# A three-layer model on one core: first weight unit in halves, position tables from long rows, odd mixer with q and k first

**Profiler page.** One profiled execution on the slowest core, in us unless ns is written; L12 is line 12 of the kernel. 1 busy time (PEld: TensorE's weight loads), 2 busy tenths in 40 slices (PEclk: granted clock), 3 DMA queues, 4 the chain that ended last, 5 costly groups with the idle time before them and its releaser, 6 DMA issues.

```text
span 1490.9 us, 22956 instructions
## 1 busy us (share of the span) xinstructions
PE 1386.3 (93%) x9133; PEld 1268.8 (85%) x9133; DVE 934.4 (63%) x1285; ACT 656.8 (44%) x846; POOL 203.4 (14%) x201
## 2 busy tenths in 40 slices
PE   5999999899799999999989999999979888899996
PEld 5999987678799999999888879999968876799995
DVE  4655566775556566555646656555687747776767
ACT  4444353654434454434535445343436433255452
POOL 0200004018797000000011000000021300000000
PEclk8999999999999999999989899999989979899998
DMA  6755543139756546555444135565632323455551
GB/s 202 232 195 183 183 141 113 57 63 199 205 184 196 177 155 204 191 177 195 137 146 142 57 127 182 185 195 174 194 109 92 115 69 106 149 188 189 185 186 40
DMA packets 165573, 231.83 MB, mean 155 GB/s; under 512 B 4867, under 2 KB 134082, under 8 KB 165392
## 3 DMA queue, kind: packets, MB, share of 16 engines
q1 hardware_dynamic: 161792, 221.33, 45.9%
q0 software_dynamic: 3728, 9.79, 3.7%
HBM read 230.05 MB, written 1.05 MB: 155 GB/s over the span
## 4 chain that ended last, share of the span: by engine, by line
PE 82%; DVE 9%; ACT 4%; issue 2%; DMA 2%; POOL 0%; ACTq 0%; DVEq 0%; SPq 0%; POOLq 0%
PE ps L313 26%; PE ps L314 25%; PE ps L315 25%; DVE w_lo L281 2%; DMA raw<-in_ffn_w_gate_dram 2%; PE ps L1035 1%; ACT w_hi L273 1%; PE ps L1862 1%; PE ps L463 1%; ACT h_hi L482 1%; ACT p_sb L1108 1%; PE ps L348 0%; PE ps L1661 0%; DVE x_tok L1365 0%; PE ps L349 0%
## 5 line engine op out<-in xcount | busy, mean ns | idle before, releaser
L281 DVE TENSOR_TENSOR w_lo<-raw,w_hi 128x2048 fp32r<-128x2048 f32 x209 | 484.7, 2322 | 183.5 <-ACT w_hi L273 183.4
L313 PE MATMUL ps<-h_hi,w_hi 128*128 128x256 f32 x1952 | 560.6, 287 | 14.9 <-DVE w_lo L281 7.5
L314 PE MATMUL ps<-h_hi,w_lo 128*128 128x256 f32 x1952 | 558.2, 286 | 0.0
L315 PE MATMUL ps<-h_lo,w_hi 128*128 128x256 f32 x1952 | 557.8, 286 | 0.0
L273 ACT ACTIVATE w_hi<-raw 128x2048 fp32r<-128x2048 f32 x209 | 398.5, 1911 | 294.9 <-PE ps L315 267.1
L313 PEld LDWEIGHTS ps<-h_hi,w_hi 128*128 128x128 f32 x1952 | 380.6, 195 | 20.0 <-DVE w_lo L281 7.9
L314 PEld LDWEIGHTS ps<-h_hi,w_lo 128*128 128x128 f32 x1952 | 380.9, 195 | 1.7
L315 PEld LDWEIGHTS ps<-h_lo,w_hi 128*128 128x128 f32 x1952 | 380.5, 195 | 0.0
L313 PE MATMUL ps<-w_hi,gu_hi 128*128 128x512 f32 x400 | 156.2, 391 | 0.0
L314 PE MATMUL ps<-w_hi,gu_lo 128*128 128x512 f32 x400 | 156.2, 391 | 0.0
L315 PE MATMUL ps<-w_lo,gu_hi 128*128 128x512 f32 x400 | 155.6, 389 | 0.0
(11 more groups left out here) (282 smaller groups left out, 1511.7 us busy)
## 6 DMA issues: line engine op xcount, KB each, us to landing
raw<-in_ffn_w_gate_dram SPq DMA_DIRECT2D x44, 1024.0 KB, 5.3
raw<-in_ffn_w_up_dram SPq DMA_DIRECT2D x44, 1024.0 KB, 5.4
raw<-in_ffn_w_down_dram SPq DMA_DIRECT2D x44, 1024.0 KB, 4.9
raw<-in_w_up_dram SPq DMA_DIRECT2D x22, 1024.0 KB, 5.1
raw<-in_w_in_dram SPq DMA_DIRECT2D x14, 1024.0 KB, 5.3
raw<-in_odd_w_qkv_dram SPq DMA_DIRECT2D x12, 1024.0 KB, 5.2
raw<-in_w_down_dram SPq DMA_DIRECT2D x11, 1024.0 KB, 4.9
raw<-in_even_w_in_dram SPq DMA_DIRECT2D x6, 1024.0 KB, 5.1
```

The costliest lines, as they stand in the source:

```text
L281: dve.tensor_tensor(w_lo[slot][:, :], raw[slot][:, :], w_hi[slot][:, :].bitcast(F32), ALU.subtract).then_inc(w_lo_ready, 1)
L313: mm(o, ahi, bhi, start=first, stop=False)
L314: mm(o, alo, bhi, start=False, stop=False)
L315: return mm(o, ahi, blo, start=False, stop=last)
```

**Timings so far.**

| | us |
|---|---|
| median of 3 executions | 1495.47 (1494.93 to 1496.1) |
| the profiled execution's own time | 1492.75 |
| its span | 1490.9 |
| TensorE busy in it | 1386.3 (93%) |
| VectorE, ScalarE, GpSimd busy | 934.4, 656.8, 203.4 |
| mean granted TensorE clock | 0.957 |

**Reference program.**

```python
h = rms_norm(x, ffn1_norm[layer])
x = x + 0.5 * swiglu(h, ffn1_w_gate[layer], ffn1_w_up[layer], ffn1_w_down[layer])   # D_FF = 2816
h = rms_norm(x, mix_norm[layer])
# layer 0: even_mixer (global heads and windowed heads); layer 1: odd_mixer
...
def odd_mixer(h, w_qkv, rel_bias, w_out, rows):                # 16 heads of 64, rows = 4
    q, k, v = jnp.split(h @ w_qkv, 3, axis=-1)
    ...
    return neighbourhood_attention(q, k, v, rel_bias, rows) @ w_out

# neighbourhood_attention, for each row r of 64 columns:
bias = rel_bias[:, row_bias_idx[:, None, None], col_bias_idx[None, :, :]]     # from 16 x 15 x 31
s = jnp.einsum('bchd,bacwhd->bhcaw', q_r, k_win) * scale + bias
p = jax.nn.softmax(s over the 4 x 16 window)
return jnp.einsum('bhcaw,bacwhd->bchd', p, v_win)
```

**Patch.**

1. The identity and x (in halves by columns) are loaded in another order, the first weight unit comes in two transfers, and its copy, its subtraction and its matmuls go by halves. The squares of the first norm are taken after the splits.
2. The position tables come in 4 transfers in place of 64: rows of 219 elements (876 bytes), which hold the table rows that a partition needs, one part of 8 heads at a time in the place of rowvec. GpSimd scales the rows once and adds the mask while it expands them into the tables. The first part is requested before the even attention has ended.
3. The odd mixer begins with q and k (whose first unit is now multiplied by halves), V goes to banks 4 and 5 and then 6 and 7, the banks are waited for on VectorE's scaling alone, and the attention has four output banks, with other steps for the evictions. VectorE's part of an eviction is one step later, in the even attention too. The output projection begins one step earlier.
4. In the first mixer's norm the second unit's subtraction goes ahead of the last quarter's low part.

```diff
+REL_N = 5 * REL_W + GRID_W
...
+        rel_rows = rowvec[:, :, :].rearrange("p a n -> p (a n)")[:, 0:8 * REL_N]
...
+        start_in = sem("start_in")
+        start_hi = sem("start_hi")
+        start_lo = sem("start_lo")
+        def split_hi_start(act, part):
+            f = slice(part * UNIT // 2, (part + 1) * UNIT // 2)
+            if part == 0:
+                act.wait_ge(start_in, 16)
+            else:
+                act.wait_ge(w_landed[0], 16)
+            act.activation(w_hi[0][:, f], raw[0][:, f], ACT.Copy).then_inc((start_hi, w_hi_ready)[part], 1)
+        def split_lo_start(dve, part):
+            f = slice(part * UNIT // 2, (part + 1) * UNIT // 2)
+            dve.wait_ge((start_hi, w_hi_ready)[part], 1)
+            dve.tensor_tensor(w_lo[0][:, f], raw[0][:, f], w_hi[0][:, f].bitcast(F32),
+                              ALU.subtract).then_inc((start_lo, w_lo_ready)[part], 1)
+        def load_start(sp, w):
+            for part in range(2):
+                rows = slice(part * DM // 2, (part + 1) * DM // 2)
+                sp.dma_start(feat_view(raw[0])[:, 4 * part:4 * part + 4, :],
+                             w[rows, 0:256].rearrange("(k p) n -> p k n", p=P)).then_inc((start_in, w_landed[0])[part], 16)
...
-            pe.wait_ge(w_lo_ready, n + 1)
+            if n == 0:
+                pe.wait_ge(start_lo, 1)
+            else:
+                pe.wait_ge(w_lo_ready, n + 1)
             a, b = feat_view(w_hi[slot]), feat_view(w_lo[slot])
             for half in range(2):
+                if n == 0 and half == 1:
+                    pe.wait_ge(w_lo_ready, 1)
...
-                    eng.wait_ge(x_in[QUARTERS[q][0]], 16)
+                    eng.wait_ge(x_in[QUARTERS[q][1]], 16)
...
+                    if n == 3 and self.early_split:
+                        split_lo(dve, self.second_unit)
                     self.dve_lo(dve, n)
...
-                split_lo(dve, self.second_unit)
+                if not self.early_split:
+                    split_lo(dve, self.second_unit)
...
+                self.feat_first = self.late and isinstance(chunks[0], Proj.Feat)
+                self.by_dve = self.late and all(chunk.lo is not None for chunk in chunks)
...
+            def wait_banks(self, eng, chunks):
+                if self.by_dve:
+                    eng.wait_ge(self.dve_out, chunks)
+                else:
+                    self.wait_read(eng, chunks)
...
+                if self.feat_first and n == 0:
+                    feat_unit_first(pe, self.u0, chunk.bank, self.norm)
+                elif isinstance(chunk, Proj.Feat):
+                    feat_unit(pe, self.u0 + n, chunk.bank, ready=ready,
+                              between=self.norm.pe_wide if self.feat_first and n == 1 else None)
                 else:
                     tok_unit(pe, self.u0 + n, j, (chunk.bank, chunk.bank + 1), ready=ready,
-                             between=turn if self.late and n == 0 else None)
+                             between=turn if self.late and n == 0 else second_bank if j == 0 and second_free else None)
...
-                    if g % 2 == 0 and g >= 4:
-                        pe.wait_ge(self.lo, g // 2 - 1)
+                    bank = self.out_banks[g // 2]
+                    if g in self.values_after:
+                        self.values_after[g](pe)
+                    if g % 2 == 0 and bank in self.out_banks[:g // 2]:
+                        pe.wait_ge(self.lo, max(p for p in range(g // 2) if self.out_banks[p] == bank) + 1)
                     for kb in range(2):
-                        m = three(pe.matmul, PS[:, 4 + (g // 2) % 2, (g % 2) * S:(g % 2 + 1) * S], *self.v(g, kb),
+                        m = three(pe.matmul, PS[:, bank, (g % 2) * S:(g % 2 + 1) * S], *self.v(g, kb),
                                   hi[:, kb * S:(kb + 1) * S], lo[:, kb * S:(kb + 1) * S], kb == 0, kb == 1)
...
-                p = s - self.out_step
-                return None if self.causal or p < 0 or p % 2 else p // 2
+                return None if self.causal else self.pairs_at.get(s)
...
-                pair = self.pair_of(s)
+                pair = self.pair_of(s - 1)
...
-        n_mix_0 = LateNorm(1, first_unit["even_in"] + 1, 16, wides=None, **after_ffn)
+        n_mix_0 = LateNorm(1, first_unit["even_in"] + 1, 16, wides=None, early_split=True, **after_ffn)
...
-                            lambda g: bias_flat[:, g], (2, 3), out_step=8,
-                            rows_reversed=True, inputs_free=first_unit["odd_in"] + 12)
+                            lambda g: bias_flat[:, g], (2, 3), out_steps=(9, 10, 11, 13, 15, 17, 19, 21),
+                            out_banks=(4, 5, 6, 7, 4, 5, 4, 5), rows_reversed=True, inputs_free=first_unit["odd_in"] + 12)
...
-                      [odd_v(0, 0), odd_qk(0, 0, 6, 1), odd_qk(8, 0, 7, 1), odd_qk(0, 1, 6, 2), odd_qk(8, 1, 7, 3),
-                       odd_qk(0, 2, 6, 4), odd_qk(8, 2, 7, 5), odd_v(1, 7), odd_qk(0, 3, 6, 8), odd_qk(8, 3, 7, 8)])
+                      [odd_qk(0, 0, 6, 0), odd_qk(8, 0, 7, 0), odd_qk(0, 1, 6, 1), odd_qk(8, 1, 7, 2), odd_v(0, 4, 0),
+                       odd_qk(0, 2, 6, 3), odd_qk(8, 2, 7, 4), odd_qk(0, 3, 6, 6), odd_qk(8, 3, 7, 7), odd_v(1, 6, (8, 9))])
+        att_odd.values_after[4] = lambda pe: odd_in.wait_read(pe, 10)
...
-            + [("out", 0)] + att(16, 19) + [("out", 1)] + att(19, 22) + [("out", 2), ("out", 3)]
-        ODD = [("unit", 0), ("unit", 1), ("wide", 0), ("unit", 2), ("unit", 3)]
-        for s in range(8):
-            ODD += [("att", s), ("unit", 4 + s)]
-        ODD += att(8, 16) + [("out", 0)] + att(16, 19) + [("out", 1)] + att(19, 23) + [("out", 2), ("out", 3)]
-        ODD_NEEDS = {0: 3, 4: 5, 8: 8, 12: 10}
+            + [("out", 0)] + att(16, 19) + [("out", 1)] + att(19, 23) + [("out", 2), ("out", 3)]
+        ODD = [("unit", n) for n in range(3)]
+        for s in range(9):
+            ODD += [("att", s), ("unit", 3 + s)]
+        ODD += att(9, 15) + [("out", 0)] + att(15, 19) + [("out", 1)] + att(19, 23) + [("out", 2), ("out", 3)]
+        ODD_NEEDS = {0: 2, 4: 4, 5: 5, 8: 7, 12: 9}
...
-            for tb in range(TB):
-                sp.dma_start(X[:, tb, :], io["x"][0, tb * P:(tb + 1) * P, :]).then_inc(x_in[tb], 16)
             sp.dma_start(ident, io["consts"][:, 0:P]).then_inc(ident_in, 16)
+            for half in range(2):
+                f = slice(half * 512, (half + 1) * 512)
+                sp.dma_start(X[:, :, f], io["x"][0, :, f].rearrange("(t p) n -> p t n", p=P)).then_inc(x_in[half], 16)
+            load_start(sp, io["ffn1_w_gate"][0])
...
+            def load_rel(part):
+                for b in range(2):
+                    src = bass.AP(tensor=io["c_rel_bias"].tensor, offset=8 * part * REL_H * REL_W + (5 - b) * REL_W - 48,
+                                  ap=[[1, GRID_W], [REL_H * REL_W, 8], [1, REL_N]])
+                    pool.dma_start(rel_rows[b * GRID_W:(b + 1) * GRID_W, :].rearrange("p (h n) -> p h n", h=8), src)\
+                        .then_inc(bias_in, 16)
...
+            load_rel(0)
             pool.wait_ge(att_even.out_ready, 16)
-            table = io["c_rel_bias"].tensor
-            for h in range(16):
-                for r in range(4):
-                    tb, base = divmod(r * GRID_W, P)
-                    src = bass.AP(tensor=table, offset=h * REL_H * REL_W + (7 - r) * REL_W - 48,
-                                  ap=[[1, GRID_W], [REL_W, 4], [1, GRID_W]])
-                    pool.dma_start(bias[base:base + GRID_W, h, tb, :].rearrange("p (a k) -> p a k", a=4), src)\
-                        .then_inc(bias_in, 16)
-            for h in range(16):
-                pool.wait_ge(bias_in, 16 * 4 * (h + 1))
-                for tb in range(TB):
-                    plink(pool, pool.tensor_scalar(bias[:, h, tb, :], bias[:, h, tb, :], 8.0, None, ALU.mult))
-                    pool.tensor_tensor(bias[:, h, tb, :], bias[:, h, tb, :], nb_mask, ALU.add).then_inc(bias_masked, 1)
+            for part in range(2):
+                if part:
+                    load_rel(part)
+                pool.wait_ge(bias_in, 16 * 2 * (part + 1))
+                plink(pool, pool.tensor_scalar(rel_rows[:, :], rel_rows[:, :], 8.0, None, ALU.mult))
+                for h in range(8):
+                    for tb in range(TB):
+                        row = rel_rows[:, REL_N * h + 2 * REL_W * (1 - tb):REL_N * (h + 1)]
+                        row = bass.AP(tensor=row.tensor, offset=row.offset, ap=[list(row.ap[0]), [REL_W, 4], [1, GRID_W]])
+                        m = pool.tensor_tensor(bias[:, 8 * part + h, tb, :].rearrange("p (a k) -> p a k", a=4), row,
+                                               nb_mask.rearrange("p (a k) -> p a k", a=4), ALU.add)
+                if part == 0:
+                    plink(pool, m)
+                else:
+                    m.then_inc(bias_masked, 1)
...
-            n_ffn1_0.act(act)
-            split_hi(act, 0)
```

(66 more changed lines are left out.)

**Forecast.** TensorE was taken to bound the kernel nearly everywhere, so gains are its idle or low-clock time in the places touched. 6 + 11 + 4 + 1 = 22 us, 1495.5 to 1473.5, between 1462 and 1484; faster 0.95.

**After the run.** Run time went down by 2.8%.

The kernel after takes 1455.02 us (median of 4 executions, 1449.28 to 1457.26) against 1495.78 for the kernel before (4 executions, 1494.93 to 1496.26). The ratio is 0.9722, with a 95% interval of 0.9694 to 0.9751: faster by 40.8 us. The profiled execution took 1457.26 us, 35.5 less than the profiled one of before (1492.75); its span is 1455.5 us.

The account below looks back on a forecast made before the run.

Parts of the forecast that it names:

- start: Kernel start: halves let the first weight matmul begin near 12.8 us instead of 19.66; 6.9 us possible, 6 taken.
- position tables: Stretch where GpSimd fetches and masks tables: some 14 us lost to late weights and clock; 11 taken, GpSimd's additions stay.
- odd mixer: TensorE's waits of 4.6, 1.8 and 1.9 us there: q and k first and four output banks remove about half, 4 us.
- first mixer: Early subtraction in the first mixer: worth about 1 us, by the same 1.8 us wait for the second unit's subtraction.
- The landing that the forecast doubted: At the start: half a weight unit landed by 10.5 us, not shown; 6.9 us if so, 6 taken.
- The clock in the odd attention: Odd attention's last stretch at half clock throughout: 66 us instead of 42, 24 more, about 1498 us; slower given 0.03.

**Why the forecast had the direction right and the size wrong.**

The forecast was 1473.5 us, between 1462 and 1484, from four terms: start 6, position tables 11, odd mixer 4, first mixer 1. Measured was 1455.02 us against 1495.78, 40.8 us where 22 were forecast.

- **The main cause of the gain** lies in two stages with nearly equal shares. The fetching of the position tables in 256-byte pieces had held up the weights of the feed-forward that runs beside it: that stage fell from 203.8 to 189.3 us. The odd mixer fell from 160.7 to 145.6 us, mostly because TensorE's idle time in it went from 16.0 to 4.1.
- **Odd mixer: the step that failed.** The forecast added up three waits of TensorE from a list (4.6 for GpSimd's low parts, 1.8 for the second unit's subtraction, 1.9 for outputs), 8.3 us together, and took about half of them, 4 us. The stage measured 15.1 us: 11.9 of idle time and 3.2 of busy time. The list ended at 860 us, 30 us before the stage did, so the outputs' wait was 4.2 in all. It also held 3.4 us called issue (a wait for which the profile names no engine), which the forecast left out; 2.7 of it is where the first q unit waited for the banks of V, whose low part VectorE was still making. The stage's length less TensorE's busy time would have shown all 16 us at once. And "half" had no ground: all of the idle time but 4 us went, and 1.7 of these 4 are a wait of the attention for V's low part that the new order brings.
- **What removes them.** With the odd mixer's part of the change alone the kernel took 1476.95 us (before, 1495.22) and TensorE's idle time in the odd mixer was 5.1 us. With the wait for GpSimd put back in that kernel it was 4.9, with VectorE's evictions in their old step 5.7. With VectorE's wait alone, in the old order, it stayed at 16.7. These four had clocks of 0.92 to 0.98 there, so a difference of a microsecond between them says nothing. So it is the order (q and k first, V later and in other banks) and the output banks with their steps; no run takes these two apart. By place, the gaps ahead of the attention's tail (its steps behind the last unit of q, k and v), 1.8, 2.7, 2.9 and 1.7 us, shrank to 0.2 and 0.4, and the later ones from 6.9 to 3.5 us in all.
- **Tables: right, and shaded too far.** 14 us had been read from two stretches of nearly equal work, 150 us and 135, and 3 were held back for GpSimd's additions. Measured were 14.6. With only the 64 old transfers added to the new kernel the stage took 202.2 us again, 12.9 of them; with the old GpSimd work too it took 204.9, and the whole kernel no more (1462.9 and 1463.5). A weight unit landed after 16 to 22 us beside these transfers and after 5 to 6 without them. GpSimd's operations cost TensorE next to nothing: with the old tables put back, its two long gaps in that stage end at 358.3 and 375.7 us, and GpSimd begins at 374.2; the new kernel still makes the additions, and TensorE is idle for 0.2 us in that stage. What the longer rows are worth apart from the fewer bytes and the earlier request isn't shown.
- **Start: right in kind.** The first weight matmul was expected near 12.8 us and came at 15.3 (19.7 before). The landing that the forecast doubted was in time: the first half of the weight unit had landed at 8.2 us. ScalarE began its evictions at 10.7, not at 8.4: with the squares moved behind, it had to wait for the first turns until 9.4, and its function table's load of 1.28 us fell behind them. The stage gained 5.2 us for the 6 forecast, a little more than the 4.4 by which the first matmul came earlier, because the lower clock level covered 3.4 us of the weight matmuls in place of 5.1. No run has this part alone.
- **First mixer: 2.8 for 1.** TensorE's idle time fell by 3.4 us. The subtraction's wait (1.8 us) went, and so did three gaps of 0.3 to 0.5 us in the attention, two of which (0.5 us each) a kernel with VectorE's evictions in the old step still shows. The busy time rose by 0.6 us: the stretch of 3.4 us at the lower level behind the subtraction's wait is gone, but two later ones doubled (13.7 us in all for 10.2). No run has the early subtraction alone.
- **The clock** moves the rest. The profiled executions differ by 35.5 us, the medians by 40.8; the other 5.3 lie in executions without a trace. The recurrent mixer, which the change doesn't touch, took 2.8 us more because it had 11.3 us more at the lower level.
- **The clock in the odd attention.** The forecast had the odd attention's tail keep its clock of 0.79 and feared half clock throughout. In the 48 us that end 10 us before the stage does, it was 0.72 after, with 44.5 us busy for 42.0, so the fear came true in a small part. Ahead of the tail the lower level, 13.7 us before, was granted in none of six profiled executions with the new order. The tail varies: the lower level took 27.3 us of it in the new kernel, 17.1 to 23.9 in four other kernels with the new order, and none with the old tables put back in the new kernel, where the odd mixer's matmuls, the same in kind, took 130.0 us for 141.5 (144.7 before). In the five it began within 2 us behind the attention's wait for V's low part (1.7 to 2.1 us); with the old tables the same wait of 1.7 us stood there and the clock didn't fall. Why one execution is granted the higher level there and another isn't stays open.

**What to carry to other kernels.**

Read what a stage can give from its length less the busy time of the engine that bounds it, and from the granted clock, before adding up single waits: a list of waits ends with its window, and a wait without a named releaser costs as much as one with a name. Small transfers on another queue are paid for by whoever shares the DMA engines: look at the landing time of the large ones beside them. Moving the first use of a ScalarE function also moves the load of its table, out of a wait or into the chain. Before an operation beside another engine is priced, look whether TensorE's gaps lie beside it at all.

**What the runs showed of the hardware.**

- 256-byte pieces on GpSimd's queue took 13.0% of the 16 DMA engines' time for a MB over 60 us, weights on the other queue, without these pieces beside them, 5.0%. A 1 MB transfer beside the pieces landed after 16 to 22 us in place of 5 to 6.
- TensorE's time at the lower level differs between executions with the same instructions in the odd mixer: 27.3 us of it after, none with the old tables put back, though the idle time there was larger (6.5 us for 4.1). With the wait on VectorE alone the ten executions of one program ran from 1482.4 to 1494.8 us.
- At the lower level idle time hides: the same odd mixer is idle for 4.1 us at a clock of 0.91, 4.8 at 0.94 (old transfers added) and 6.5 at 1.00 (old tables), which fits that the other engines have less time to be ready when the matmuls are faster. Of the 11.5 us by which the matmuls are faster at 1.00 than at 0.91, 9.1 reach the stage.
- VectorE and GpSimd slow each other. In the new kernel VectorE's subtraction of a 128x2048 unit took 2.3 us alone and 2.3 to 4.8 (median 2.7) beside GpSimd's work on the tables, and GpSimd's additions of 128x256 took 0.7 us beside VectorE's operations that read the sums of matmuls (h_lo, x_tok), and 2.7 to 2.8 us where one met a whole subtraction.
